# A hybrid decoder trunk on eight cores: the hand-written order of its steps set anew

## The chip, the cores and the metric

The kernel runs on all 8 cores of one Trainium2 chip (trn2). Time is device microseconds (us) of the slowest core. The work is split by batch and sequence: core c takes batch c // 4 and 1024 of the 4096 positions, with a halo of 512 positions before them that it computes again for itself, so that no core waits for another.

## The reference, cut to what matters

Four layers, each over 2 x 4096 positions of width 2048. One input projection feeds banded attention (16 heads of 64, 2 key heads, a window of 128, a sink per head, a shared relative bias) and a causal pooling mixer (windows 2, 4, 8, 16); each is multiplied by its own gate, and both go through one output projection. A gated embedding is added, and the sum is normalised.

```python
def hybrid_layer(x, p_i, ...):
    h = einsum('bsd,dc->bsc', x, w_in) + b_in
    q, k, v, g_attn, u_pool, g_pool = split(h)
    a = banded_sink_attention(q, k, v, sinks, bias_hqk, valid) * silu(g_attn)
    b = multiscale_pool(u_pool, w_pool, pool_scale) * silu(g_pool)
    mix = concatenate([a, b]) @ w_out
    ple = sigmoid(x @ w_gate_ple) * (p_i @ w_ple)
    return layer_norm(ALPHA * x + mix + ple, ln_gain, ln_bias)
```

## The kernel before, in words

**Passes.** A core goes through nine passes (PASSES, line 38), p0 to p8: three in layer 0, two in each later layer, over nb blocks of 128 positions with N = 128 nb columns: N is 512, 512, 384, 640, 640, 512, 640, 384, 640. Activations stand with channels on partitions and positions along the free axis. X holds the residual in f32, XB the same in bf16 for the matmuls, AB the gated branches, which are the input of the output projection.

**Chunks.** A pass is 66 chunks (SLOTS). A chunk is 16 weight blocks of 128 x 128 multiplied with N columns into one or two PSUM banks (line 488; V, with the operands the other way, lines 444 to 458). K and V are one chunk each, Q, GA (attention gate), U (pool input) and GP (pool gate) eight each, G (embedding gate) sixteen: 50 input chunks, sorted by `Pass.order`; then the 16 chunks O of the output projection. The weights of a chunk, 128 x 2048, come by a DMA that POOL issues (line 861) into a ring of four slots, WS: the DMA of a chunk waits until the chunk four places earlier has been multiplied. Chunk results rotate through PSUM banks 0 to 3.

**Small steps between the chunks.** An attention unit is one pair of heads (j, of 8) and one block (i, of nb): score matmul S (line 351), DVE adds the bias (751) and takes the maximum (757), ACT takes exponentials (569), DVE a reciprocal (770), POOL multiplies by it (909), PE transposes T (363), ACT copies the transposes to SBUF ("turn", 576), PE multiplies with the values, PV (379), and DVE multiplies a group of units by the gate into AB (777). The pool mixer: ACT writes U (555), POOL saves its last 16 columns for the next pass (926, step "save", 1.4 slots after the start of the chunk), DVE clears the part before the sequence where the first block is in the pass (668), sums (672, 678) and takes a difference (689), PE multiplies by a 256 x 256 map, M (403), DVE writes AB (704). The embedding: PE computes E (391), DVE multiplies by the gate (713) and adds to X (725); its input, PB, is loaded once a pass by POOL (line 895, step "p"), and a load may start only when the last E of the pass before has read the old one. M and E go through one PSUM bank, B_AUX, in pieces of at most 512 columns, so two pieces where N is 640. Last, POOL copies the last block of keys and values for the next pass (931, 933, step "carry"), after the last PV.

**The end of a pass.** For every O chunk d: DVE adds it to X (784, step "y"), ACT squares (583), DVE adds the result to a running sum SG (791, "sum_y") and its square to a running sum HP (797, "sum_sq"). Then ACT and DVE split both sums into two bf16 parts (590 "high", 802 "low"), PE multiplies them by ones (415, 416, step "stat"; placed in the V chunk of the next pass), DVE copies the means out (813, 817, 819) and runs 13 short steps, "chain" (826 to 841), to the reciprocal root; then DVE and ACT normalise the 16 row blocks (847, 849, 596, 599, step "ln"), spread over the next pass. SG and HP are also where the gates GA and GP are held.

**What sets the order.** `schedule` (line 102) gives every step a time in slots (one slot is one chunk) counted from the start of its pass, and sorts the steps of each engine by it. Each engine then runs its list strictly in that order, with semaphore waits for what a step needs. So the constants are not delays: they say only what stands before what in each of five queues (PE, ACT, DVE, POOL, and SP for DMAs). A step whose input isn't there yet holds up everything behind it in its queue. SP's queue holds the table of biases of each pair j (line 950, 4.5 slots before its first unit; two buffers) and, in layer 0, loads of X for the next pass by row block d, each of which waits until the embedding step of the same d has used the block in the pass before (line 962). The names of the diff: a unit's S stands at UNIT + 5.6 j + 5.6 i / nb, its T and PV follow TRANSPOSE and VALUES later; GATE, MIX, MAP, PLE place the GA, U, GP and G chunks among the others; EMBED and PRODUCT are the places of E and M after the start of their chunk, RESID that of the addition to X, SUM and DIFF those of the pool steps, SUM_Y, SUM_SQ and SQUARE those of the sums after an O chunk, STAT, CHAIN and APPLY those of the statistics. A list that is sorted by "t0 - 17" has its load of PB 17 slots before the pass that needs it.

Of the kernel before, what the change touches and what calls it, by code (L numbers as in the profile page):

```python
# [32 lines left out]

FIRST = 4
NEG = -1.0e30
RECIP, NORM, TRANSPOSE, VALUES = 0.9, 1.1, 1.9, 2.7
GATE = 4.4

PASSES = ((0, 1, 4), (0, 5, 4), (0, 9, 3), (1, 2, 5), (1, 7, 5), (2, 3, 4), (2, 7, 5), (3, 4, 3), (3, 7, 5))

# [29 lines left out]
class Pass:  # L70
# [18 lines left out]
    def order(self):  # L89

        want = [(0, "K", 0), (1, "V", 0), (2, "Q", 0)]
        for j in range(8):
            if j:
                want.append((5.6 * j - 0.9, "Q", j))
            want.append((5.6 * j + GATE, "GA", j))
        for g in range(4):
            want += [(11.5 * g + 3.2, "U", 2 * g), (11.5 * g + 5.2, "U", 2 * g + 1)]
            want += [(11.5 * g + 9.4, "GP", 2 * g), (11.5 * g + 11.4, "GP", 2 * g + 1)]
        want += [(3.9 + 3.0 * d, "G", d) for d in range(DC)]
        return [(name, k) for _, name, k in sorted(want)]  # L100


def schedule():

    tensor, scalar, vector, pool, sync = [], [], [], [], []
    for p in range(len(PASSES)):
        P = Pass(p)
        t0 = SLOTS * p
        last = p == len(PASSES) - 1
        order = P.order()  # L110
        for s, (name, k) in enumerate(order):
            t = t0 + s
            tensor.append((t, "chunk", p, name, k))
            pool.append((t - 2.95, "w", p, name, k))
            if name == "K":
                scalar.append((t + 1.05, "K", p, 0))
            elif name == "V":
                vector.append((t + 1.05, "V", p, 0))
            elif name == "Q":
                scalar.append((t + 1.05, "Q", p, k))  # L120
            elif name == "GA":
                scalar.append((t + 1.05, "GA", p, k))
                vector.append((t + 1.3, "GA", p, k))
            elif name == "U":
                scalar.append((t + 1.05, "U", p, k))
                if not P.heads_layer:
                    pool.append((t + 0.6, "restore", p, k))
                if not P.ends_layer:
                    pool.append((t + 1.4, "save", p, k))
                for a in range(k // 2 + 1):  # L130
                    vector.append((t + 1.3 + 0.12 * a, "sum", p, k, a))
                vector.append((t + 1.9, "diff", p, k))
            elif name == "GP":
                scalar.append((t + 1.05, "GP", p, k))
                vector.append((t + 1.3, "GP", p, k))
                if k % 2 == 0:
                    pool.append((t - 2.0, "wp", p, k // 2))
                for n, piece in enumerate(P.pieces):
                    tensor.append((t + 1.45 + 0.3 * n, "M", p, k, n))
                    vector.append((t + 1.55 + 0.3 * n, "M", p, k, n))  # L140
            elif name == "G":
                scalar.append((t + 1.05, "G", p, k))
                pool.append((t - 1.0, "we", p, k))
                for n, piece in enumerate(P.pieces):
                    tensor.append((t + 1.3 + 0.3 * n, "E", p, k, n))
                    vector.append((t + 1.4 + 0.3 * n, "E", p, k, n))
                vector.append((t + 1.85, "X", p, k))
        for j in range(8):
            sync.append((t0 + 3.3 + 5.6 * j - 4.5, "bias", p, j))
            if P.has_first:  # L150
                vector.append((t0 + 3.3 + 5.6 * j - 2.0, "mask", p, j))
            for i in range(P.nb):
                t = t0 + 3.3 + 5.6 * j + 5.6 * i / P.nb
                tensor.append((t, "S", p, j, i))
                vector.append((t + 0.12, "score", p, j, i))
                scalar.append((t + 0.3, "exp", p, j, i))
                vector.append((t + RECIP, "recip", p, j, i))
                pool.append((t + NORM, "norm", p, j, i))
                tensor.append((t + TRANSPOSE, "T", p, j, i))
                scalar.append((t + TRANSPOSE + 0.12, "turn", p, j, i))  # L160
                tensor.append((t + VALUES, "PV", p, j, i))
                if i + 1 == P.group_of(i)[1]:
                    vector.append((t + VALUES + 0.12, "AB", p, j, P.groups.index(P.group_of(i))))
        if not P.ends_layer:
            pool.append((t0 + 50.0, "carry", p))
        if P.heads_layer:
            sync.append((t0 - 10, "vb", p))
        pool.append((t0 - 17, "p", p))
        for d in range(DC):
            t = t0 + 50 + d  # L170
            tensor.append((t, "chunk", p, "O", d))
            pool.append((t - 2.95, "w", p, "O", d))
            vector.append((t + 1.05, "y", p, d))
            scalar.append((t + 1.2, "square", p, d))
            if d:
                vector.append((t + 1.3, "sum_y", p, d))
                vector.append((t + 1.5, "sum_sq", p, d))

        t = t0 + SLOTS
        scalar += [(t + 0.6, "high", p, 0), (t + 0.65, "high", p, 1)]  # L180
        vector += [(t + 0.75, "low", p, 0), (t + 0.8, "low", p, 1)]
        for n in range(3 if P.N > 512 else 2):
            tensor.append((t + 1.1 + 0.3 * n, "stat", p, n))
            vector.append((t + 1.2 + 0.3 * n, "stat", p, n))
        vector += [(t + 1.95 + 0.11 * n, "chain", p, n) for n in range(13)]
        for d in range(DC):
            at = t + 4.0 + (0.5 if last else 2.7) * d
# [13 lines left out]
def build_program(counts):  # L201
# [300 lines left out]
    def scalar(act):  # L502
        act.wait_ge(*dve_did["tables"])
        for step in to_scalar:
# [79 lines left out]
                    *act_did.of(("square", p, k)))  # L584
            elif what == "high":
                act.wait_ge(*dve_did["sum_sq", p, DC - 1])
                if not P.ends_layer:
                    act.wait_ge(*pool_did["save", p, 7])
                parts = (UU, UW)[k][:, 0:NMAX].bitcast(BF16)
# [262 lines left out]
    def gpsimd(pool):  # L852
# [19 lines left out]
        for step in to_pool:  # L872
            what = step[1]
            if what == "w":
                if step[2:] != (0, "K", 0):
                    weights(*step[2:])
            elif what == "wp":
                p, g = step[2:]
# [206 lines left out]
```

## Time and profile before

| what | value |
|---|---|
| three runs | 2848.16, 2850.09, 2964.0 us (median 2850.09) |
| the profiled execution | 2848.8 us |
| its span, first to last instruction, slowest core (core 7) | 2847.2 us |
| spans of the eight cores | 2825.3 to 2847.2 us |
| granted TensorE clock, mean of a core | 0.975 to 0.980 of 2.4 GHz |
| busy time PE, DVE, ACT, POOL | 2572.3, 1710.4, 1170.6, 816.8 us |

The profile is one execution, seen on the slowest core. PE is TensorE's matmuls, PEld its weight loads, DVE is VectorE, ACT ScalarE, POOL GpSimd, SP SyncE. "Idle before <- releaser" is the time in which an engine stood still before an instruction, with what ended the wait. psum, xb, ab, ws and so on are the kernel's tiles; L488 is line 488. Of the three runs the third, 2964.0 us, lies apart from the two others.

### The profile page before, as it was taken

The page shows a single profiled execution, that of the slowest core. Times are in us where ns is not written, and L with a number is a line of the kernel's source. Part 1 is how long each engine was busy: PE and PEld are TensorE (multiplying, and loading weights), DVE is VectorE, ACT ScalarE, POOL GpSimd, SP SyncE. Part 2 cuts the span into 40 slices and gives each one's busy share as a digit, 9 for nine tenths or more (in the row PEclk, how much of TensorE's full clock was granted, in tenths as well). Part 3 has the DMA queues.
Part 4 walks back from the last instruction along what each step waited for, and adds up shares of the span by engine and source line. Part 5 has one row for each costly group of instructions (what it writes and reads, how often), then busy time and mean ns, then how long its engine had stood idle before and what let it go on. Part 6 is the DMA issues. An engine that isn't in the chain of part 4 may idle for free.

```text
span 2847.2 us, 55497 instructions; the slowest of 8 cores (2825.3 to 2847.2 us)
## 1 busy us (share of the span) xinstructions
PE 2572.3 (90%) x17908; PEld 1426.5 (50%) x17908; DVE 1710.4 (60%) x3022; ACT 1170.6 (41%) x2533; POOL 816.8 (29%) x1499
## 2 busy tenths in 40 slices
PE   5988999998889999999999989999999888999992
PEld 3444444445545555555555444455555444555551
DVE  1545566556646666566665766566665665566657
ACT  1433155415523554145541455245541454254422
POOL 2333143314322332123331333123331333133310
PEclk9999999999999999999999999999999999999996
DMA  9998989899997665866668777866658798977672
GB/s 139 170 182 154 155 152 162 145 157 156 163 164 126 114 111 95 131 104 116 111 101 124 123 126 126 143 118 114 114 96 136 127 157 149 156 134 128 121 116 85
DMA packets 157045, 377.38 MB, mean 133 GB/s; under 512 B 19808, under 2 KB 74592, under 8 KB 156768
## 3 DMA queue, kind: packets, MB, share of 16 engines
q0 software_dynamic: 124368, 334.48, 72.9%
q1 hardware_dynamic: 32400, 39.35, 4.6%
q8 instruction: 156, 2.56, 0.4%
q14 instruction: 121, 0.99, 0.1%
HBM read 699.81 MB, written 8.39 MB: 249 GB/s over the span
## 4 chain that ended last, share of the span: by engine, by line
PE 64%; DVE 13%; issue 9%; DMA 6%; ACT 6%; POOL 1%; DVEq 1%; ACTq 0%; SPq 0%; POOLq 0%
PE psum L488 54%; DMA ws<-wO 4%; ACT sc L569 2%; DVE sc L751 2%; PE psum L379 2%; PE psum L363 2%; PE psum L391 2%; DMA bt<-bias 2%; DVE nm L757 2%; PE psum L351 2%; PE psum L458 1%; DVE x L847 1%; ACT tt L542 1%; PE psum L403 1%; DMA ws<-wA 1%
## 5 line engine op out<-in xcount | busy, mean ns | idle before, releaser
L488 PE MATMUL psum<-xb,ws 128*128 128x512 bf16 (+2 forms) x10448 | 1826.9, 320 | 5.4 <-ACT sc L569 2.4
L488 PEld LDWEIGHTS psum<-xb,ws 128*128 128x128 bf16 x10448 | 880.1, 98 | 682.6 <-issue 27.1
L488 PE MATMUL psum<-ab,ws 128*128 128x512 bf16 (+2 forms) x3328 | 545.7, 326 | 38.7 <-DMA ws<-wO 35.0
L569 ACT ACTIVATE sc<-sc,nm 128x257 bf16<-128x257 f32 x608 | 306.3, 507 | 590.2 <-DVE nm L757 587.7
L909 POOL TENSOR_SCALAR sc<-sc,rd 128x256 bf16<-128x256 bf16 x608 | 360.1, 597 | 545.0 <-DVE rd L770 520.8
L488 PEld LDWEIGHTS psum<-ab,ws 128*128 128x128 bf16 x3328 | 284.1, 99 | 297.1 <-issue 61.8
L861 POOL DMA_DIRECT2D ws<-wA x305 | 167.8, 550 | 641.0 <-PE psum L488 318.2
L583 ACT ACTIVATE tt<-x 128x640 f32<-128x640 f32 (+2 forms) x135 | 88.4, 655 | 460.1 <-DVE x L784 460.1
L751 DVE TENSOR_TENSOR sc<-psum,bt 128x512 f32<-128x512 f32 x304 | 208.3, 685 | 92.5 <-PE psum L351 91.8
L784 DVE SCALAR_TENSOR_TENSOR x<-psum,x 128x640 f32<-128x640 f32 (+2 forms) x144 | 103.8, 721 | 242.1 <-PE psum L488 242.1
L576 ACT ACTIVATE pt<-psum 128x512 bf16<-128x512 bf16 x304 | 178.7, 588 | 132.9 <-PE psum L363 132.2
L757 DVE TENSOR_REDUCE nm<-sc 128x2 f32<-128x514 f32 x304 | 209.5, 689 | 32.1 <-DVE sc L751 0.9
L713 DVE SCALAR_TENSOR_TENSOR tt<-tt,psum 128x512 f32<-128x512 f32 (+1 forms) x208 | 112.6, 542 | 150.9 <-PE psum L391 96.2
L861 POOL DMA_DIRECT2D ws<-wO x144 | 76.8, 534 | 404.2 <-PE psum L488 389.3
L363 PE MATMUL psum<-idb,sc 128*128 128x128 bf16 x1216 | 118.8, 221 | 39.2 <-POOL sc L909 32.8
L861 POOL DMA_DIRECT2D ws<-wG x144 | 80.0, 555 | 238.9 <-PE psum L488 158.1
L379 PE MATMUL psum<-pt,vv 128*128 128x128 bf16 x1216 | 117.4, 219 | 33.8 <-ACT pt L576 32.7
L599 ACT ACTIVATE x<-x,colst 128x640 f32<-128x640 f32 (+2 forms) x144 | 120.7, 838 | 45.7 <-DVE x L849 31.5
L363 PEld LDWEIGHTS psum<-idb,sc 128*128 128x128 bf16 x1216 | 84.3, 98 | 96.4 <-issue 56.1
L351 PE MATMUL psum<-kk,qb 128*128 128x512 bf16 x304 | 116.3, 383 | 16.8 <-DVE sc L751 11.6
L561 ACT ACTIVATE tt<-psum 128x640 f32<-128x640 f32 (+2 forms) x144 | 88.2, 612 | 97.8 <-PE psum L488 73.3
L379 PEld LDWEIGHTS psum<-pt,vv 128*128 128x128 bf16 x1216 | 83.3, 98 | 88.3 <-issue 50.9
(93 smaller groups left out, 2202.6 us busy)
## 6 DMA issues: line engine op xcount, KB each, us to landing
ws<-wA POOLq DMA_DIRECT2D x306, 512.0 KB, 6.6
ws<-wG POOLq DMA_DIRECT2D x144, 512.0 KB, 6.4
ws<-wO POOLq DMA_DIRECT2D x144, 512.0 KB, 7.1
bt<-bias SPq DMA_DIRECT2D x72, 256.0 KB, 6.6
we<-wE POOLq DMA_DIRECT2D x144, 64.0 KB, 4.9
x<-xT SPq DMA_DIRECT2D x32, 256.0 KB, 8.5
outT<-x SPq DMA_DIRECT2D x16, 320.0 KB, 2.2
wp<-wP POOLq DMA_DIRECT2D x36, 128.0 KB, 5.2
```

The source lines that it names most:

```text
L351: pe.matmul(bank(B_S).rearrange("p (a b) -> p a b", a=2), lhsT=QB[:, j % 2, 128 * i:128 * i + 128], rhs=KK[:, :, 128 * i:128 * i + 256], s ...
L363: mm = pe.transpose(out[:, 256 * h + 128 * k:256 * h + 128 * k + 128], probs[:, 128 * k:128 * k + 128], IDB[:, :])
L379: mm = pe.matmul(out, lhsT=VV[:, i + k, 64 * h:64 * h + 128], rhs=PT[:, b, 128 * n:128 * n + 128], start=(n == 0), stop=(n == 3))
L488: mm = pe.matmul(PS(base + lo, base + hi), lhsT=W[:, dc, :], rhs=src[:, lo:hi], start=(m == 0), stop=(m == DC - 1))
L569: act.activation(out=s.bitcast(BF16)[:, 0:257], in_=s[:, 0:257], func=AF.Exp, bias=NM[:, b, h:h + 1], accum_out=DEN[:, b, h:h + 1]).then_i ...
L576: act.activation(out=PT[:, u % 2, :], in_=bank(B_T).bitcast(BF16)[:, 0:512], func=AF.Copy).then_inc(*act_did.of(("turn", p, k, i)))
L599: act.activation(out=xs, in_=xs, func=AF.Identity, bias=col(l, C_B + k), scale=col(l, C_G + k)).then_inc(*act_did.of(("ln", p, k)))
L713: dve.scalar_tensor_tensor(out=t, in0=t, scalar=1.0, in1=bank(B_AUX, hi - lo), op0=ALU.add, op1=ALU.mult).then_inc(*dve_did.of(("E", p, k, ...
L751: dve.tensor_tensor(out=SC[:, b, :, 0:256].rearrange("p h (a b) -> p h a b", a=2), in0=bank(B_S).rearrange("p (h a b) -> p h a b", h=2, a= ...
L757: dve.tensor_reduce(out=NM[:, b, :], in_=SC[:, b, :, 0:257], axis=mybir.AxisListType.X, op=ALU.max, negate=True).then_inc(*dve_did.of(("sc ...
L861: pool.dma_start(out=WS[:, n % RING, :], in_=src).then_inc(*w_landed[n % RING].of(n))
L909: pool.tensor_scalar(out=probs, in0=probs, scalar1=RD[:, b, h:h + 1], scalar2=1.0, op0=ALU.mult, op1=ALU.mult).then_inc(*pool_did.of(("nor ...
```

## The change

All places of the schedule are given names and most get new values; two things outside the schedule change as well. Old to new: UNIT 3.3 to 3.35, TRANSPOSE 1.9 to 2.0, VALUES 2.7 to 3.0, GATE 4.4 to 4.35, MIX 3.2 to 2.8, MAP 9.4 to 9.9, PLE 3.9 to 3.3, SUM 1.3 to 1.75, DIFF 1.9 to 3.2, PRODUCT 1.45 to 1.5, EMBED 1.3 to 1.5, RESID 1.85 to 2.0, SUM_Y 1.3 to 1.35, SUM_SQ 1.5 to 1.1, STAT 1.1 to 1.05, CHAIN 0.11 to 0.035 (0.11 is kept in the last pass), APPLY 4.0 to 3.95; QUERY, RECIP, NORM and SQUARE keep theirs. The load of PB goes from 17 to 14.5 slots before its pass, the copy of keys and values from 50.0 to 51.4. "high" now waits for the last sum_y too, as the two sums change places. At the start POOL issues the weights of V in the middle of the loads of x, and no longer behind them.

```diff
-RECIP, NORM, TRANSPOSE, VALUES = 0.9, 1.1, 1.9, 2.7
-GATE = 4.4
+UNIT = 3.35
+RECIP, NORM, TRANSPOSE, VALUES = 0.9, 1.1, 2.0, 3.0
+QUERY, GATE = -0.9, 4.35
+MIX, MAP = 2.8, 9.9
+PLE = 3.3
+STAT, CHAIN, APPLY = 1.05, 0.035, 3.95
+SUM, DIFF, PRODUCT, RESID = 1.75, 3.2, 1.5, 2.0
+EMBED, SUM_Y, SUM_SQ, SQUARE = 1.5, 1.35, 1.1, 1.2
...
-                    vector.append((t + 1.3 + 0.12 * a, "sum", p, k, a))
-                vector.append((t + 1.9, "diff", p, k))
+                    vector.append((t + SUM + 0.12 * a, "sum", p, k, a))
+                vector.append((t + DIFF, "diff", p, k))
...
-                    tensor.append((t + 1.3 + 0.3 * n, "E", p, k, n))
-                    vector.append((t + 1.4 + 0.3 * n, "E", p, k, n))
-                vector.append((t + 1.85, "X", p, k))
+                    tensor.append((t + EMBED + 0.3 * n, "E", p, k, n))
+                    vector.append((t + EMBED + 0.1 + 0.3 * n, "E", p, k, n))
+                vector.append((t + RESID, "X", p, k))
...
         if not P.ends_layer:
-            pool.append((t0 + 50.0, "carry", p))
+            pool.append((t0 + 51.4, "carry", p))
...
-        pool.append((t0 - 17, "p", p))
+        pool.append((t0 - 14.5, "p", p))
...
             if d:
-                vector.append((t + 1.3, "sum_y", p, d))
-                vector.append((t + 1.5, "sum_sq", p, d))
+                vector.append((t + SUM_Y, "sum_y", p, d))
+                vector.append((t + SUM_SQ, "sum_sq", p, d))
...
-        vector += [(t + 1.95 + 0.11 * n, "chain", p, n) for n in range(13)]
+        vector += [(t + STAT + 0.85 + (0.11 if last else CHAIN) * n, "chain", p, n) for n in range(13)]
...
             elif what == "high":
                 act.wait_ge(*dve_did["sum_sq", p, DC - 1])
+                act.wait_ge(*dve_did["sum_y", p, DC - 1])
...
-        pool.dma_start(out=WS[:, 0, :], in_=wA_d[0, 0]).then_inc(*w_landed[0].of(0))
-        for q in range(4):
+        def first_x(q):
...
+        weights(0, "K", 0)
+        first_x(0)
+        first_x(1)
+        weights(0, "V", 0)
+        first_x(2)
+        first_x(3)
```

## Rows read from the trace of the kernel before

**Rows 1.** The page: span, and busy time of PE with its share.
```profile
span 2847.2 us, 55497 instructions; the slowest of 8 cores (2825.3 to 2847.2 us)
...
PE 2572.3 (90%) x17908; PEld 1426.5 (50%) x17908; DVE 1710.4 (60%) x3022; ACT 1170.6 (41%) x2533; POOL 816.8 (29%) x1499
```

**Rows 2.** Windows p0 to p3, p7: length; PE, PEld, DVE, ACT, POOL; PEclk, DMA share, GB/s.
```profile
44.00:338.00 294.00, 271.52 (x1578) 134.23 (x1579) 150.04 (x282) 99.01 (x240) 88.61 (x164) 0.98 0.96 166
338.00:622.00 284.00, 265.30 (x1453) 127.61 (x1451) 176.32 (x301) 125.50 (x276) 94.69 (x173) 0.99 0.89 154
622.00:863.00 241.00, 208.38 (x1356) 122.29 (x1355) 146.58 (x276) 105.72 (x236) 78.76 (x143) 0.96 0.96 160
863.00:1213.00 350.00, 336.12 (x2658) 197.73 (x2655) 212.11 (x390) 147.24 (x319) 93.79 (x177) 1.00 0.68 114
...
2206.00:2461.00 255.00, 215.12 (x1373) 125.77 (x1374) 158.52 (x309) 108.34 (x234) 79.18 (x144) 0.94 0.89 150
```

**Rows 3.** Waits of PE, whole span: total us, times, longest us.
```profile
PE psum L488 <- DMA ws<-wO: 35.0, 20, 5.7
PE psum L363 <- POOL sc L909: 32.8, 23, 3.5
PE psum L379 <- ACT pt L576: 32.7, 28, 2.5
...
PE psum L415 <- DVE uw L802: 14.2, 7, 5.6
PE psum L403 <- DVE rd L770: 12.5, 9, 3.1
PE psum L351 <- DVE sc L751: 11.6, 6, 3.6
PE psum L391 <- DVE tt L713: 10.6, 13, 1.7
```

**Rows 4.** Waits of all engines, whole span: three of POOL and DVE.
```profile
DVE x L784 <- PE psum L488: 242.1, 144, 8.2
...
POOL pb L895 <- PE psum L391: 74.4, 8, 12.2
...
DVE uu L668 <- POOL uh L926: 33.7, 21, 3.6
```

**Rows 5.** Timeline at the start of O in p3: start us, us, what, idle before.
```profile
1137.48 0.75 POOL L895 DMA_DIRECT2D pb<-pT  x1 [12.23 <-PE psum L391]
1138.23 0.55 POOL L861 DMA_DIRECT2D ws<-wO  x1
...
1145.43 14.82 PE L488 MATMUL psum<-ab,ws 128*128 128x512 bf16 x95 [2.54 <-DMA ws<-wO]
```

**Rows 6.** Timeline in p5: one PV that waits.
```profile
1671.81 0.92 ACT L599 ACTIVATE x<-x,colst 128x640 f32<-128x640 f32 x1
1672.63 0.58 ACT L576 ACTIVATE pt<-psum 128x512 bf16<-128x512 bf16 x1
...
1673.36 0.38 PE L379 MATMUL psum<-pt,vv 128*128 128x128 bf16 x4 [2.32 <-ACT pt L576]
```

**Rows 7.** Timeline from p6 to p7: last sum, statistics, V, first units.
```profile
2203.27 0.82 DVE L797 TENSOR_TENSOR hp<-hp,tt 128x640 f32<-128x640 f32 x1
...
2206.84 0.38 PE L415 MATMUL psum<-uu,ones 128*128 128x512 bf16 x1 [2.07 <-DVE uw L802]
...
2215.82 0.69 DVE L645 TENSOR_TENSOR vv<-psum,vbt 128x512 bf16<-128x512 f32 x1 [3.23 <-PE psum L458]
...
2228.16 0.58 PE L351 MATMUL psum<-kk,qb 128*128 128x512 bf16 x1 [3.62 <-DVE sc L751]
```

**Rows 8.** Windows after the statistics of p3 and of p6: as rows 2.
```profile
1216.00:1222.00 6.00, 5.33 (x86) 4.83 (x85) 2.57 (x5) 0.00 (x0) 0.02 (x1) 1.00 0.25 50
...
2208.30:2215.50 7.20, 6.57 (x65) 5.81 (x66) 2.34 (x6) 0.00 (x0) 0.00 (x0) 0.59 0.31 62
```

**Rows 9.** Timeline at the start of p0: the first matmul of V.
```profile
44.23 1.86 PE L458 MATMUL psum<-ws,ab 128*128 128x128 bf16 x16 [10.12 <-DMA ws<-wA]
```

More of the change, by code:

```diff
@@ L93, in order @@
             if j:
-                want.append((5.6 * j - 0.9, "Q", j))
+                want.append((5.6 * j + QUERY, "Q", j))
             want.append((5.6 * j + GATE, "GA", j))
         for g in range(4):
-            want += [(11.5 * g + 3.2, "U", 2 * g), (11.5 * g + 5.2, "U", 2 * g + 1)]
-            want += [(11.5 * g + 9.4, "GP", 2 * g), (11.5 * g + 11.4, "GP", 2 * g + 1)]
-        want += [(3.9 + 3.0 * d, "G", d) for d in range(DC)]
+            want += [(11.5 * g + MIX, "U", 2 * g), (11.5 * g + MIX + 2.0, "U", 2 * g + 1)]
+            want += [(11.5 * g + MAP, "GP", 2 * g), (11.5 * g + MAP + 2.0, "GP", 2 * g + 1)]
+        want += [(PLE + 3.0 * d, "G", d) for d in range(DC)]
         return [(name, k) for _, name, k in sorted(want)]
@@ L138, in schedule @@
                 for n, piece in enumerate(P.pieces):
-                    tensor.append((t + 1.45 + 0.3 * n, "M", p, k, n))
-                    vector.append((t + 1.55 + 0.3 * n, "M", p, k, n))
+                    tensor.append((t + PRODUCT + 0.3 * n, "M", p, k, n))
+                    vector.append((t + PRODUCT + 0.1 + 0.3 * n, "M", p, k, n))
             elif name == "G":
@@ L144, in schedule @@
                 for n, piece in enumerate(P.pieces):
-                    tensor.append((t + 1.3 + 0.3 * n, "E", p, k, n))
-                    vector.append((t + 1.4 + 0.3 * n, "E", p, k, n))
-                vector.append((t + 1.85, "X", p, k))
+                    tensor.append((t + EMBED + 0.3 * n, "E", p, k, n))
+                    vector.append((t + EMBED + 0.1 + 0.3 * n, "E", p, k, n))
+                vector.append((t + RESID, "X", p, k))
         for j in range(8):
-            sync.append((t0 + 3.3 + 5.6 * j - 4.5, "bias", p, j))
+            sync.append((t0 + UNIT + 5.6 * j - 4.5, "bias", p, j))
             if P.has_first:
-                vector.append((t0 + 3.3 + 5.6 * j - 2.0, "mask", p, j))
+                vector.append((t0 + UNIT + 5.6 * j - 2.0, "mask", p, j))
             for i in range(P.nb):
-                t = t0 + 3.3 + 5.6 * j + 5.6 * i / P.nb
+                t = t0 + UNIT + 5.6 * j + 5.6 * i / P.nb
                 tensor.append((t, "S", p, j, i))
@@ L173, in schedule @@
             vector.append((t + 1.05, "y", p, d))
-            scalar.append((t + 1.2, "square", p, d))
+            scalar.append((t + SQUARE, "square", p, d))
             if d:
-                vector.append((t + 1.3, "sum_y", p, d))
-                vector.append((t + 1.5, "sum_sq", p, d))
+                vector.append((t + SUM_Y, "sum_y", p, d))
+                vector.append((t + SUM_SQ, "sum_sq", p, d))
         t = t0 + SLOTS
@@ L182, in schedule @@
         for n in range(3 if P.N > 512 else 2):
-            tensor.append((t + 1.1 + 0.3 * n, "stat", p, n))
-            vector.append((t + 1.2 + 0.3 * n, "stat", p, n))
-        vector += [(t + 1.95 + 0.11 * n, "chain", p, n) for n in range(13)]
+            tensor.append((t + STAT + 0.3 * n, "stat", p, n))
+            vector.append((t + STAT + 0.1 + 0.3 * n, "stat", p, n))
+        vector += [(t + STAT + 0.85 + (0.11 if last else CHAIN) * n, "chain", p, n) for n in range(13)]
         for d in range(DC):
-            at = t + 4.0 + (0.5 if last else 2.7) * d
+            at = t + (4.0 if last else APPLY) + (0.5 if last else 2.7) * d
             vector.append((at, "ln", p, d))
@@ L874, in gpsimd @@
             if what == "w":
-                if step[2:] != (0, "K", 0):
+                if step[2:] not in ((0, "K", 0), (0, "V", 0)):
                     weights(*step[2:])
```

## The prediction, on record before the change was run

> **What bounds the kernel now.** I read the page first: PE is busy for 2572.3 of 2847.2 us [rows 1], so the change, which removes no work, can only win what is left of 275 us of standing still, and what a low clock costs. Next the windows by pass [rows 2]. They give the length of a slot, a pass over 66: 284 / 66 = 4.30 us where N is 512, 350 / 66 = 5.30 where it is 640, 241 / 66 = 3.65 where it is 384. PE's idle time is 19 us in p1, 33 in p2, 14 in p3 and 40 in p7: the narrow passes suffer most, since their slots are short while the steps between chunks keep much of their latency. The same rows carry a second limit. The DMA engines are busy for 0.96 x 294 = 282 us of p0, 0.96 x 241 = 231 of p2, 0.89 x 255 = 227 of p7, but only 0.68 x 350 = 238 of p3. If a pass needs some 230 us of DMA whatever its length, p0 and p2 can shrink by about 10 us each, p7 by up to 28, and the others are free. Then PE's waits [rows 3]. They fall into three kinds: weights of the first O chunks, T and PV which wait for POOL or ACT, and pieces of E, M and S which wait for DVE. Last, timelines around one case of each [rows 5 to 7, 9].
>
> **The start of O.** In p3 POOL stands at the load of PB for 12.23 us until the last E has been multiplied; the weights of the third O chunk are issued behind it, at 1138.23, and PE waits for them until 1145.43 [rows 5]. Eight such loads hold POOL for 74.4 us [rows 4]. In the new order the load stands 2.5 slots later, at slot 51.5, behind the weights of five O chunks; the last E piece stands at 50.8, so the load hardly waits. The copy of keys and values moves too, from 50.0 to 51.4; the last PV is at 50.03 at the latest, so it finds its input ready. Behind both are only weights for chunk O5 and later, whose ring slots come free after that. PE's waits at L488 for wO are 35.0 us in 20 [rows 3]; eight of them are the one behind the load of PB, up to 5.7 us; the rest are short, in the narrow passes, where the DMA engines have no air [rows 2], and may stay. I leave 5 us and take 30 off. Bounds: 15, if the queue has another blocker, and 35.
>
> **PV and T.** PV waits 32.7 us in 28, T 32.8 us in 23 [rows 3]. In the case of p5 the turn is behind two normalising steps on ACT, ends at 1673.21, and PV waited 2.32 us for it [rows 6]. PV now stands 0.3 slot later against its unit, 0.2 later against its T: 1.29 and 0.86 us at N = 512. A mean wait is 32.7 / 28 = 1.17 us, so a shift of that size takes most short waits and part of the long ones: 18 us off, bounds 8 and 28. T goes 0.1 slot later, 0.37 to 0.53 us, against a mean of 32.8 / 23 = 1.43: 23 x 0.4 = 9. DVE also gives something: the pool sums stood at 1.3 and the halo copy that they wait for at 1.4, so DVE stood for 33.7 us in 21 waits [rows 4], with scores and reciprocals behind it. At 1.75 that is gone. I take 13 off for T in all, bounds 3 and 25.
>
> **Pass starts.** After the statistics DVE runs one chain step, then waits 3.23 us for V [rows 7] with the other twelve behind it, and the first score behind those: PE's second S waits 3.62 us. With CHAIN at 0.035 four more chain steps stand ahead of V, inside that wait. Waits of this kind are 11.6 us in 6 [rows 3]: 8 off, bounds 0 and 12.
>
> **E and M.** Second pieces wait 10.6 us for E's own first piece and 12.5 us for DVE, held at a reciprocal [rows 3]. E stands 0.2 slot later, M 0.05: I take 8 off, bounds 0 and 20.
>
> **The start.** V's weights wait behind the loads of x: 10.12 us of PE idle [rows 9]. They now come after two of four loads, which pushes the rest of x back by one load of half a megabyte, 0.524 MB / 166 GB/s = 3.2 us at p0's rate [rows 2]. So V starts some 6 us sooner, but the weights of Q and U land no earlier: 4 off, bounds 0 and 6.
>
> **What it adds.** sum_sq now comes before sum_y, so DVE waits for ACT's square after each O chunk, with sum_y and the next y queued behind it. A step of ACT on 640 columns is at most 0.92 us [rows 6]. That is covered: DVE waits 242.1 us for PE at y in 144 times [rows 4], 1.7 us each, and a chunk of 640 columns, 16 x 640 / 2.4 GHz = 4.27 us, holds three DVE steps of 0.82 [rows 7] and the square, 3.4 us. Without that cover each chunk would cost the excess. At the end of a pass it is not covered: the last sum_y, as long as the sum_sq of rows 7, 0.82 us at 640 columns, now follows the last sum_sq, "high" waits for it, and "low" and the statistics wait for "high". The statistics also stand 0.05 slot earlier, which shows as more wait. Seven waits for them are 14.2 us now [rows 3]; nine pass ends at 0.82 scaled by width (0.66 at 512, 0.49 at 384) make 6.2, and with the 0.05 slot 7 us; bounds 4, if the two ends without a wait now have room, and 31 with the clock, below. Behind the waiting "high" on ACT stand its second half and the keys of the next pass, which are needed two slots later. The third attention gate of a 640-column pass stands at 22.05 on ACT and the multiplication that must free its buffer at 22.15 on DVE: an inversion that was not there, 4 passes, about 0.5 us each, 2 us, bounds 0 and 8. What else moves has slack: in the new list every reader of U, DF, TT and HP stands over 0.9 slot behind what it needs. In SP's queue the bias of pair 5 in p0 was behind a load of x that needs the embedding step of row block 6; that chunk moves from slot 24 to 22, the others by less, so this gives at most 3 us, inside T's bounds.
>
> **The sum.** Off: 30 + 18 + 13 + 8 + 8 + 4 = 81. Waits in a row of five queues partly come back: PE is early at the next one. I give back a third of the 47 of the middle terms, 16, which also keeps p0 and p2 within what the DMA share allows. Fewer stops also raise the clock: p7 has 0.94 where p3 has 1.00 [rows 2], 0.06 x 255 = 15 us; I take 5 of it. Net: 81 - 16 + 5 - 7 - 2 = 61 us. From the profiled execution, 2848.8 us (the span and 1.6 around it), that is 2788; its time is 1.3 us below the median shown. I predict 2788.
>
> A rule that speaks against part of this: after the statistics of p6, with stops of 2.07 us and shorter ones, the granted clock is 0.59 over 7.2 us, much of it at 1.2 GHz, a loss of 0.41 x 7.2 = 3 us, while after those of p3 it stays at 1.00, 2.4 GHz [rows 8]. The Trainium skill, "TensorE: Matmul & The Clock Gate", section "A second HAM failure mode: psum-queue depth-cycling", says that short idles between groups of matmuls make the clock fall and rise again and so cost more than themselves. By that rule the longer wait for the statistics could cost its 3 us at each boundary; p6 agrees, p3 does not. It is the second rival.
>
> **Rivals.** First: the waits come back. T, PV, E, M and S share ACT and DVE, whose order between them is as accidental as before; then only the start of O, the start and a third of the rest count: 2848.8 - 30 - 4 - 16 + 9 = 2808. For it: PV's waits are due to whatever stands before the turn on ACT [rows 6], and that list is reshuffled too. Against it: DVE's blocked time falls.
>
> Second, slower: the late sums. Place: V's chunk at eight boundaries; price 0.9 us of wait, 3 us at a low clock [rows 8] and 2 us for the first scores behind them, 8 x 5.9 = 47, and 1 at the end. It decides once the clock falls at nearly every boundary and the middle terms come back whole, so that only the start of O and the start are won: 2848.8 + 48 - 30 - 4 = 2863. For it the boundary after p6; against it that after p3, where V ran at full clock [rows 8].
>
> Third: more. If the DMA share is elastic, nothing comes back and the clock gives all 15: 2848.8 - 81 - 15 + 9 = 2762, and some of what p2 and p7 still stand, together 73 us, on top: about 2750. The Trainium skill, "Perfetto Trace Analysis", section "Roofline", gives 358 GB/s of HBM for a core; by an estimate from it a pass of 66 weights of 1.05 MB needs 193 us, below p2's 231. The trace has the engines busy 0.96 of p2 at 160 GB/s [rows 2], so the share is kept for the forecast.
>
> That the change doesn't do what it says can be excluded: all lists are sorted by these numbers.
>
> **How the numbers follow.** Forecast 0.57, the range of its own 2766 to 2805; waits come back 0.31; slower 0.04; more 0.08. Two per cent, about what a measurement of this kernel can tell from no change, is 57 us: 2793. Of the forecast's 0.57 some 0.45 lies below that, and the third rival: faster 0.53. Slower by over 2% would need 2907: 0.02. Within 2%: 0.45. The range for 8 in 10 goes from near the third rival to beyond the first: 2755 to 2822.
>
> **What would show it.** Right: no wait of PE on wO over 1 us outside p2 and p7, POOL's 74.4 us at PB near nothing; PV's waits at about 15 us; first matmul of V near 38 us; the wait for the statistics near 20 us. Wrong: PV and T still over 50 us together (the first rival), a granted clock near 0.6 after several boundaries (the second), or new waits of PE on ACT's gates.

## The result and the profile after

The changed kernel takes 2724.4 us (median of four runs, 2723.3 to 2724.6) against 2850.8 for the kernel before on the same chip: 0.956 of it, with an interval of 0.954 to 0.958, so 126 us less. The forecast was 2788, the range 2755 to 2822: the direction holds, the gain is twice the 61 us forecast, and the time lies under the range, beyond even the third rival's 2750. Executions in which one die shows a lower clock, and which take some per cent longer for it, are left out of all comparisons here.

The page, against [rows 1]: the span, and the engines' busy times.

```profile
span 2723.1 us, 55515 instructions; the slowest of 8 cores (2704.5 to 2723.1 us)
...
PE 2547.3 (94%) x17908; PEld 1423.8 (52%) x17908; DVE 1706.4 (63%) x3022; ACT 1174.6 (43%) x2533; POOL 808.6 (30%) x1499
```

The number of matmuls is the same. PE now stands still for 2723.1 - 2547.3 = 175.8 us where it was 274.9, so 99 us less, and it is busy for 25 us less. (The busy time differs little from core to core: 2563 to 2574 us before and 2543 to 2547 now, on the cores of which all matmuls are recorded.)

The windows by pass, p0 to p3 and p7, with the columns of [rows 2].

```profile
37.37:324.56 287.19, 268.37 (x1586) 131.78 (x1585) 151.63 (x282) 103.15 (x243) 89.85 (x168) 0.99 1.00 172
324.56:591.73 267.17, 262.36 (x1445) 128.92 (x1444) 176.01 (x300) 126.20 (x276) 95.16 (x173) 0.99 0.98 163
591.73:829.99 238.26, 209.89 (x1375) 122.85 (x1373) 148.81 (x280) 107.04 (x238) 80.58 (x143) 0.98 1.00 164
829.99:1161.71 331.72, 329.88 (x2638) 195.42 (x2636) 208.26 (x386) 145.81 (x315) 91.97 (x177) 1.00 0.72 118
2105.48:2343.35 237.87, 211.81 (x1394) 123.92 (x1393) 161.01 (x313) 110.27 (x238) 82.53 (x145) 0.98 0.98 163
```

Read the first number after the colon, and the DMA share, the last but one. p2 is now 238 us long with its DMA engines always busy, p0 287 likewise, p7 238 at 0.98: three passes have come down onto the DMA limit that the prediction took from [rows 2], near 0.72 x 331.7 = 239 us where N is 384 or 640. p0, p2 and p7 got 7, 3 and 17 us shorter, where the prediction allowed about 10, about 10 and up to 28. That the DMA engines set the length of these passes is argued and not shown: no run took load off them, and of the 28 us that PE still stands in p2, 13.5 are waits for weights and the rest short waits for POOL, DVE and ACT. p3, with a share of 0.72, has little left on PE either, 331.7 - 329.9 = 2 us.

PE's waits over the whole span, as [rows 3]: total us, times, longest.

```profile
PE psum L422 <- DVE uw L810: 20.6, 7, 6.6
PE psum L495 <- DMA ws<-wA: 15.5, 16, 5.8
PE psum L370 <- POOL sc L923: 14.4, 13, 3.0
PE psum L495 <- DMA ws<-wO: 13.2, 15, 2.6
...
PE psum L358 <- DVE sc L759: 1.6, 2, 1.1
...
PE psum L398 <- DVE tt L721: 0.9, 5, 0.2
...
PE psum L410 <- DVE rd L778: 0.7, 1, 0.7
```

The lines have shifted by seven or eight: T's L363 is L370 here, E's L391 is L398, M's L403 is L410, S's L351 is L358, the statistics' L415 is L422. PV (L379 before, now L386) has no line left: 32.7 us in 28 waits became none. E's 10.6 became 0.9, M's 12.5 became 0.7, S's 11.6 became 1.6, T's 32.8 became 14.4, wO's 35.0 became 13.2. Only the statistics wait longer, 20.6 for 14.2, and waits for wA at these chunks grew from 1.3 to 15.5, as the DMA share lets one expect. All rows of PE in this view add to 231 us before and 131 after: 100 of the 126. One core is shown; on the mean of the eight cores they add to 222 and 124, and a single row can differ more (T's wait for POOL is 21.8 to 32.8 us before, core by core). Most of what is left is the 25 us of PE's busy time. The mean granted clock of this core against that of before, 0.983 for 0.977, is about 0.006 x 2723 = 16 us of them by an estimate. For some 10 us I have no cause.

Two other engines' waits, against [rows 4].

```profile
DVE hp L805 <- ACT tt L590: 132.5, 135, 1.4
...
DVE x L792 <- PE psum L495: 97.1, 125, 4.3
...
DVE uu L676 <- POOL uh L940: 5.6, 7, 1.4
```

DVE's wait at the pool sums fell from 33.7 to 5.6 us. POOL's 74.4 us at the load of PB has no line any more. With sum_sq ahead of sum_y DVE now waits 132.5 us for ACT's square (6.4 before), and in return 97.1 us instead of 242.1 for the O chunk itself; PE waits for the addition to X only 1.9 us in all. So the prediction's "that is covered" holds inside the O chunks.

### The profile page after: what moved, and what is told of

Its sections match the earlier page's. It is cut to its first block, busy times and chain, and to the rows that moved or that the text cites. A ratio compares the mean times of both kernels' runs of the same rounds, so it can differ in the third digit from the quotient of the medians.

```text
span 2723.1 us, 55515 instructions; the slowest of 8 cores (2704.5 to 2723.1 us)
## 1 busy us (share of the span) xinstructions
PE 2547.3 (94%) x17908; PEld 1423.8 (52%) x17908; DVE 1706.4 (63%) x3022; ACT 1174.6 (43%) x2533; POOL 808.6 (30%) x1499
## 4 chain that ended last, share of the span: by engine, by line
PE 77%; DMA 8%; DVE 7%; issue 5%; ACT 2%; POOL 1%; DVEq 0%; SPq 0%; ACTq 0%; POOLq 0%
PE psum L495 66%; DMA ws<-wO 2%; DMA ws<-wA 2%; PE psum L370 2%; PE psum L386 2%; PE psum L358 2%; PE psum L398 2%; DMA ws<-wG 1%; PE psum L410 1%; PE psum L465 1%; DMA bt<-bias 1%; DVE x L855 1%; DVE sc L759 1%; DVE nm L765 1%; ACT sc L576 1%
## 5 line engine op out<-in xcount | busy, mean ns | idle before, releaser
L495 PE MATMUL psum<-xb,ws 128*128 128x512 bf16 (+2 forms) x10448 | 1824.9, 319 | 29.6 <-DMA ws<-wA 15.5
L495 PE MATMUL psum<-ab,ws 128*128 128x512 bf16 (+2 forms) x3328 | 536.1, 322 | 16.2 <-DMA ws<-wO 13.2
L923 POOL TENSOR_SCALAR sc<-sc,rd 128x256 bf16<-128x256 bf16 x608 | 352.4, 587 | 378.3 <-DVE rd L778 364.1
L765 DVE TENSOR_REDUCE nm<-sc 128x2 f32<-128x514 f32 x304 | 209.5, 689 | 32.8 <-DVE sc L759 1.8
L805 DVE TENSOR_TENSOR hp<-hp,tt 128x640 f32<-128x640 f32 (+2 forms) x135 | 97.5, 722 | 132.5 <-ACT tt L590 132.5
L792 DVE SCALAR_TENSOR_TENSOR x<-psum,x 128x640 f32<-128x640 f32 (+2 forms) x144 | 103.8, 721 | 98.0 <-PE psum L495 97.1
L370 PE MATMUL psum<-idb,sc 128*128 128x128 bf16 x1216 | 117.6, 219 | 16.8 <-POOL sc L923 14.4
L358 PE MATMUL psum<-kk,qb 128*128 128x512 bf16 x304 | 115.1, 379 | 5.7 <-DVE tmp L702 2.6
L370 PEld LDWEIGHTS psum<-idb,sc 128*128 128x128 bf16 x1216 | 84.6, 98 | 67.3 <-issue 25.0
L386 PE MATMUL psum<-pt,vv 128*128 128x128 bf16 x1216 | 117.4, 219 | 0.1
```

The lines of the kernel that those rows point to most:

```text
L358: pe.matmul(bank(B_S).rearrange("p (a b) -> p a b", a=2), lhsT=QB[:, j % 2, 128 * i:128 * i + 128], rhs=KK[:, :, 128 * i:128 * i + 256], s ...
L370: mm = pe.transpose(out[:, 256 * h + 128 * k:256 * h + 128 * k + 128], probs[:, 128 * k:128 * k + 128], IDB[:, :])
L386: mm = pe.matmul(out, lhsT=VV[:, i + k, 64 * h:64 * h + 128], rhs=PT[:, b, 128 * n:128 * n + 128], start=(n == 0), stop=(n == 3))
L495: mm = pe.matmul(PS(base + lo, base + hi), lhsT=W[:, dc, :], rhs=src[:, lo:hi], start=(m == 0), stop=(m == DC - 1))
L765: dve.tensor_reduce(out=NM[:, b, :], in_=SC[:, b, :, 0:257], axis=mybir.AxisListType.X, op=ALU.max, negate=True).then_inc(*dve_did.of(("sc ...
L923: pool.tensor_scalar(out=probs, in0=probs, scalar1=RD[:, b, h:h + 1], scalar2=1.0, op0=ALU.mult, op1=ALU.mult).then_inc(*pool_did.of(("nor ...
```

## The experiments

Each kernel is put together from the old and the new constants; "alone" is the kernel before with one part new, "taken back" is the changed kernel with one part old. Differences of parts alone are against the kernel before, those of parts taken back against the changed one.

**The loads alone.**

```diff
-            pool.append((t0 + 50.0, "carry", p))
-        pool.append((t0 - 17, "p", p))
+            pool.append((t0 + 51.4, "carry", p))
+        pool.append((t0 - 14.5, "p", p))
```

> The kernel before with one part of the change alone: the load of the embedding input 14.5 instead of 17 slots before its pass and the copy of keys and values at 51.4 instead of 50.0. Theory A (a wait that goes from one place of a queue is gone for good, parts add up): PE's waits of 35 us for output weights fall by 24 to 30, and the time with them, 25 to 30 us below before. Rival B (waits come back at the next place, and only all parts together win): 5 to 15 us below before, with longer waits for weights or for T and PV in the same passes.

Measured: 2816.6 us, 0.9895 (0.9878 to 0.9912), 30.0 us off, the term of the forecast. The waits for wO went from 35.0 to 9.5 us on the two cores profiled, and from 32.4 to 10.9 on the mean of the eight cores, so 22 less. The mean granted clock rose from 0.9770 to 0.9796, some 7 us by an estimate (0.0026 x 2810). T's waits for POOL did not change, 25.6 and 25.3 us on the mean: in POOL's list all normalising steps of a pass stand ahead of the load of PB. So the wait gave less than its 30, and the clock made up for it.

**The attention units alone, then taken back.**

```diff
-RECIP, NORM, TRANSPOSE, VALUES = 0.9, 1.1, 1.9, 2.7
+RECIP, NORM, TRANSPOSE, VALUES = 0.9, 1.1, 2.0, 3.0
```

> The kernel before with TRANSPOSE 2.0 and VALUES 3.0 alone. Theory A: PE's waits for PV (32.7 us) vanish, those for T fall by a third, nothing else grows: 40 to 45 us below before. Rival B: PV's waits shrink by half and T's stay, as both hang on what stands before them on ACT and DVE: 10 to 20 us below before. A third reading, that the places of the DVE steps (pool sums, embedding) are what freed T and PV: 0 to 10 us.

> The kernel after with TRANSPOSE and VALUES back at 1.9 and 2.7. Theory A: 40 to 45 us above after, PV's waits back at some 30 us. Rival B (parts are needed together): more than what the part alone wins, 60 us or more. If the other parts had already freed ACT and DVE: under 20 us.

Measured: alone 2832.4 us, 0.994 (0.992 to 0.996), 17 us off; taken back 2735.1, 11 us more than the changed kernel (14 by the ratios to the kernel before, 0.961 for 0.956). PE's waits at PV in the kernel with this part alone:

```profile
PE psum L386 <- ACT pt L583: 6.8, 10, 1.3
```

26 of PV's 32.7 us are gone by this part, yet without it PV stands for only 10 in all: something else in the change relieves the same wait. And the units alone are worth 17 us and not the 27 put on them (18 for PV, 9 for T), as E stood longer in this run, 30 us in all at L398 where it was 22.

**The places of the pool and embedding steps on DVE, alone.**

```diff
-1.3 (sum)  1.9 (diff)  1.45 (M)  1.85 (X)  1.3 (E)
+SUM, DIFF, PRODUCT, RESID = 1.75, 3.2, 1.5, 2.0
+EMBED = 1.5
```

> The kernel before with the later places of the pool and embedding steps alone (SUM 1.75, DIFF 3.2, PRODUCT 1.5, RESID 2.0, EMBED 1.5). Theory A: PE's waits in E and M (38 us) fall to under 10, those for T by some 5: 30 to 35 us below before. Rival B: 5 to 10 us, as the second pieces still wait for a DVE that is held at a reciprocal.

Measured: 0.9882 (0.986 to 0.990), 34 us off, where the forecast had 12 for these edits (8 for E and M, 4 of T's 13). PE's waits at PV and E in this kernel:

```profile
PE psum L386 <- ACT pt L583: 17.9, 20, 2.0
PE psum L398 <- DVE tt L721: 9.6, 6, 2.0
```

PV's wait halved, although no constant of PV or of its turn was touched. E, whose own places moved, got little: 22 us in all became 13. M even lost, 16.6 us in all became 20.3, of which 10.2 are now waits for the pool's difference (L697, L705), whose place went from 1.9 to 3.2. What these edits freed is DVE. It had stood at three kinds of steps for an input from POOL or ACT, with scores and reciprocals behind it. Before, it stood 33.7 us at pool sums for POOL's copy [rows 4], and two more rows, at E for its gate and at pool sums for U:

```profile
DVE tt L713 <- ACT tt L561: 34.9, 36, 2.0
...
DVE uw L672 <- ACT uu L555: 32.0, 27, 2.5
```

With the DVE places alone new:

```profile
DVE uu L676 <- POOL uh L939: 9.6, 10, 2.4
...
DVE tt L721 <- ACT tt L568: 6.3, 9, 1.8
...
DVE uw L680 <- ACT uu L562: 5.8, 10, 1.3
```

Together, 101 us of DVE's waits became 22. The prediction counted the first of the three rows, for T, and not the two others.

**The places of the input chunks and UNIT, alone.**

```diff
-UNIT (3.3)  GATE = 4.4  U at 3.2  GP at 9.4  G at 3.9
+UNIT = 3.35
+QUERY, GATE = -0.9, 4.35
+MIX, MAP = 2.8, 9.9
+PLE = 3.3
```

> The kernel before with the places of the chunks and of the units' start alone (UNIT, GATE, MIX, MAP, PLE). Theory A2 (formed after the first four runs: what was mis-sized are the steps that DVE stood at, and the parts add up; loads 30, DVE places 33, units 11 to 17, so about 48 us are still to be found): the chunk places bring 10 to 25 us, through fewer waits of ACT and DVE at gates and pool steps. Rival B2: they bring nothing or lose by themselves (up to 10 us above before), and the 48 us come from the statistics and chain.

Measured: 2821.5 us, 0.9894 (0.988 to 0.991), 30 us off. The prediction had priced this at 2 us of loss. PE's waits:

```profile
PE psum L386 <- ACT pt L583: 14.3, 19, 2.3
PE psum L398 <- DVE tt L721: 11.9, 17, 1.4
```

Again PV, which isn't named in the edit, has lost half of its wait. In all, E went from 22.0 to 13.7 us and M from 16.6 to 7.5, while T's waits for POOL rose from 25.6 to 34.5 on the mean of the eight cores. The theory that the gain comes from later T and PV falls short here, and the next runs divide this part.

> The kernel before with the embedding gate chunks placed 0.6 slot earlier (PLE 3.3) alone; the first of two halves of the chunk places, which together brought 30 us. Theory C (the chunks' results reach ACT at other places, so that turn and the gates no longer stand behind each other; both halves count): 10 to 20 us below before, with PV's, E's and M's waits of 72 us down to some 55. Rival D (all comes from the pool chunks): 0 to 5 us.

> The kernel before with the pool input chunks 0.4 slot earlier and the pool gate chunks 0.5 later (MIX 2.8, MAP 9.9) alone. Theory C: 10 to 20 us below before. Rival D: 25 to 30 us below, M's waits of 16.6 us under 8.

> The kernel before with GATE, MIX, MAP and PLE but the old UNIT. If UNIT carries it: 5 to 8 us below before, the sum of the two parts measured. If the three chunk places win only together: 22 to 30 us below.

> The kernel before with UNIT 3.35 and GATE 4.35 alone; GATE by itself changes no place in the list of chunks, so this is the shift of all attention units by 0.05 slot against everything else. If UNIT carries the chunk places' 30 us: 20 to 25 us below before. If the chunk places win only together: 0 to 6 us.

Measured: PLE alone 1.0002 (0.999 to 1.0013), nothing; MIX and MAP alone 0.998 (0.997 to 0.999), 6 us off; all chunk places with the old UNIT 0.9985 (0.9965 to 1.0006), which can't be told from nothing; UNIT with GATE 0.994 (0.992 to 0.996), 17 us off. GATE by itself changes no place in the list of chunks. So most of the 30 us hang on UNIT, that is on 0.05 slot, 0.2 us; the rest comes only together with it. (The chunk places with the old UNIT did take 13 us out of PE's waits, 222 to 209 on the mean of the eight cores, but the mean granted clock was 0.974 for 0.977, some 8 us by an estimate. Why it was lower there is open.)

What a shift of 0.2 us can do is seen at one unit of p5. ACT in the kernel before, timeline, columns as [rows 6]:

```profile
1682.58 0.52 ACT L569 ACTIVATE sc<-sc,nm 128x257 bf16<-128x257 f32 x1 [4.38 <-DVE nm L757]
...
1683.59 0.91 ACT L596 ACTIVATE xb<-x,colst 128x640 bf16<-128x640 f32 x1
1684.59 0.92 ACT L599 ACTIVATE x<-x,colst 128x640 f32<-128x640 f32 x1
1685.41 0.67 ACT L539 ACTIVATE hp<-psum,colst 128x512 f32<-128x512 f32 x1
1685.98 0.68 ACT L542 ACTIVATE tt<-psum,hbias 128x512 f32<-128x512 f32 x1
1686.55 0.59 ACT L576 ACTIVATE pt<-psum 128x512 bf16<-128x512 bf16 x1
```

The same unit with UNIT and GATE alone new:

```profile
1669.58 0.92 ACT L604 ACTIVATE xb<-x,colst 128x640 bf16<-128x640 f32 x1 [2.71 <-DVE x L857]
1670.59 0.92 ACT L607 ACTIVATE x<-x,colst 128x640 f32<-128x640 f32 x1
1671.42 0.67 ACT L546 ACTIVATE hp<-psum,colst 128x512 f32<-128x512 f32 x1
1671.99 0.68 ACT L549 ACTIVATE tt<-psum,hbias 128x512 f32<-128x512 f32 x1
1672.56 0.51 ACT L576 ACTIVATE sc<-sc,nm 128x257 bf16<-128x257 f32 x1
...
1673.55 0.58 ACT L583 ACTIVATE pt<-psum 128x512 bf16<-128x512 bf16 x1
```

And the PV of this unit, before and with UNIT and GATE alone new (two kernels, one line each):

```profile
1687.29 0.38 PE L379 MATMUL psum<-pt,vv 128*128 128x128 bf16 x4 [1.88 <-ACT pt L576]
```

```profile
1674.27 0.38 PE L386 MATMUL psum<-pt,vv 128*128 128x128 bf16 x4 [0.17 <-ACT pt L583]
```

Before, the exponential stood at the head of ACT's queue and waited 4.38 us for its maximum; two normalising steps and two read-outs of a chunk (L539, L542), 3.2 us of work, stood behind it, and then ahead of the turn. With UNIT 0.05 later the exponential sorts behind those four: they run first (the first of them now waits 2.71 us for its own input), the exponential finds its input without a wait, and the turn follows it at once. The order of the turn among the chunk's steps did not change; what changed is that the step with the longest wait no longer stands ahead of work that could run sooner. Sorting the constants of both versions shows how often it happens: with UNIT alone, 30 exponentials go behind a gate's read-out they stood ahead of.

The same exchange reaches M through DVE. In p4, before, ACT's exponential waits 3.33 us with the read-out of a pool gate behind it; DVE's multiplication by this gate waits for that read-out, DVE's copy of M's first piece to AB comes behind it, and PE's second piece of M waits for the copy:

```profile
1356.15 0.83 DVE L655 SCALAR_TENSOR_TENSOR hp<-tt,hp 128x640 f32<-128x640 f32 x1 [3.56 <-ACT tt L542]
```

```profile
1357.99 0.37 PE L403 MATMUL psum<-df,wp 128*128 128x128 bf16 x2 [3.07 <-DVE rd L770]
```

The same two steps with UNIT and GATE alone new:

```profile
1346.86 0.83 DVE L663 SCALAR_TENSOR_TENSOR hp<-tt,hp 128x640 f32<-128x640 f32 x1 [0.91 <-ACT tt L549]
```

```profile
1348.69 0.27 PE L410 MATMUL psum<-df,wp 128*128 128x128 bf16 x2 [0.34 <-DVE rd L778]
```

The row of PE names the reciprocal (rd), the step that DVE ended last before it, but that one takes 0.16 us; what DVE had stood at was the gate. PE's waits at M and E under this name were 12.5 and 9.7 us before and are 5.3 and 1.0 with UNIT and GATE alone, 16 us less, more than the 12 of PV (32.7 to 20.4). In return T's waits for POOL rose from 25.6 to 34.7 us on the mean of the eight cores, which isn't traced further. It isn't all of the story: the PV of [rows 6] still waited 2.31 us in this run, and none at all in the changed kernel.

**Taking these two parts back, and both alone together.**

> The kernel after with the pool and embedding steps back at their old places, once more, since one undisturbed run of it stood at 2776 us and alone the same places brought 33 us to the kernel before. If the parts add up: 30 to 37 us above after. If the DVE places are needed by the others: 45 to 55 us above after, with E's, T's and PV's waits all back in part.

> The kernel after with UNIT, GATE, MIX, MAP and PLE at their old values. If parts add up: 25 to 33 us above after. If they are needed by the others, as the DVE places were: 45 us or more above. If what they free is freed by the others too: under 15.

> The kernel before with the DVE places and the chunk places together. Sum of the two alone: 33 + 30 = 63 us below before, about 2786. Need for each other: 75 us or more, about 2770. Overlap, since both freed the same waits of PV: 45 us, about 2804.

Measured: without the DVE places 2777.6 us, 53 more than the changed kernel (in a first run, e7, 2776.2, a single time without an interval); without the chunk places and UNIT 2748.9, 25 more (by the ratios to the kernel before these are 56 and 26); both on the kernel before 0.9785 (0.974 to 0.983), 61 us off, near the 34 + 30 of each alone. The E rows of the changed kernel without the DVE places, and of both together on the kernel before:

```profile
PE psum L398 <- DVE tt L721: 18.8, 15, 3.8
```

```profile
PE psum L398 <- DVE tt L721: 0.8, 4, 0.2
```

E is where the parts need each other. Over all its releasers it waits 22.0 us before, 13.0 with the DVE places alone, 13.7 with the chunk places alone, and 0.8 with both. M needs both, too: 16.6 us before, 20.3 with the DVE places alone, 7.5 with the chunk places alone, 5.3 with both, since the later difference alone leaves M 0.3 slot behind it at the narrowest, where that was 1.55, and the chunk places make it 1.3. PV is where the parts cover each other: 26, 15 and 18 us by units, DVE places and chunk places alone, 59 together of 33 that are there.

**The ends of the passes.** STAT, CHAIN, APPLY and the order of the sums alone, CHAIN alone, and the order of the sums taken back.

```diff
-STAT (1.1)  CHAIN (0.11)  APPLY (4.0)  sum_y at 1.3  sum_sq at 1.5
+STAT, CHAIN, APPLY = 1.05, 0.035, 3.95
+SUM_Y, SUM_SQ = 1.35, 1.1
```

> The kernel before with STAT, CHAIN, APPLY and the exchange of the two sums alone. Theory A2: the earlier chain takes 8 to 15 us off at the first scores of each pass and the exchange of the sums puts 7 on: 0 to 8 us below before. Rival B2: 20 to 40 us below before. If the clock falls at the boundaries: above before.

> The kernel before with CHAIN 0.035 alone. The prediction has 8 us for this and a loss of 7 for the exchange of the sums; the two with STAT and APPLY measured 15 to 20 us below before. If the chain carries it all and the exchange costs what the wait for the statistics shows (6 us more): 20 to 25 us below before. If the exchange is what brings it: 5 to 8 us.

> The kernel after with the old order of the two sums (sum_y before sum_sq). The prediction has the exchange at 7 us of loss, so 5 to 9 us below after, with PE's wait for the statistics down from 30 us to some 23. If the exchange buys something in the output chunks, as it was not seen to: at or above after.

> The kernel after, unchanged, as the measure for the next run: 2724 us, ratio to before 0.954 to 0.958.

> The kernel after with the old order of the two sums, sum_y before sum_sq. If the exchange is the loss that the prediction has: 4 to 8 us below the kernel after of the same call, with the wait for the statistics 5 to 6 us shorter. If the exchange brings something in the kernel after: above it.

Measured: all alone 0.9938 (0.991 to 0.996), 18 us off; CHAIN alone 0.9969 (0.995 to 0.998), 9 off, S's waits from 16.9 to 8.5 us. With the old order of the sums, 2720.2 and 2720.4 us in a first run, too few for an interval; in a second, on the same chip as the changed kernel, 2715.2 to 2717.8 us against 2724.7 to 2726.0: 0.9535 (0.952 to 0.955) and 0.9563 (0.955 to 0.958) of the kernel before. The exchange costs some 8 us, and the kernel without it beats both. Its wait for the statistics, to be read beside the 20.6 of the changed kernel:

```profile
PE psum L422 <- DVE uw L810: 14.9, 7, 5.7
```

These 6 us are not what the time gains, as other waits, wO's first, are longer in return: on the mean of the eight cores all of PE's rows add to 121 us without the exchange and 123 with it, in the same run. The mean granted clock is 0.9850 without it and 0.9828 with it, some 6 us by an estimate, and so the larger part.

## Why the prediction was wrong

**What held.** The start of O: 30 forecast, 30.0 measured alone, though to the point by luck, since the waits on wO gave 22 and the clock some 7; in the changed kernel the waits on wO of over 1 us lie in p2 and p7, but for one of 1.9 us in p0. The chain: 8 forecast, 8.8 measured. The late sums: 7 forecast with the 0.05 slot, 8 measured for the exchange, and the wait for the statistics is at 20.6 us as said; but of the 8 the waits give about 2 and the clock some 6, where the forecast had put all 7 on the wait. V's first matmul stands at 37.37 us, "near 38 us". The boundary from p6 to p7 shows two of these, against [rows 7]:

```profile
2104.25 0.83 DVE L805 TENSOR_TENSOR hp<-hp,tt 128x640 f32<-128x640 f32 x1 [1.05 <-ACT tt L590]
2105.18 0.82 DVE L799 TENSOR_TENSOR sg<-sg,x 128x640 f32<-128x640 f32 x1
...
2108.75 0.38 PE L422 MATMUL psum<-uu,ones 128*128 128x512 bf16 x1 [3.05 <-DVE uw L810]
...
2126.37 0.38 PE L358 MATMUL psum<-kk,qb 128*128 128x512 bf16 x1 [1.11 <-DVE sc L759]
```

sum_y (L799) stands last, 0.82 us long, and the statistics wait 3.05 us for 2.07; in return the second S waits 1.11 for 3.62.

**The step that failed: "What else moves has slack".** The prediction looked for readers that now stand ahead of their input, and the chunk places with UNIT came out at 2 us of loss. They gain 30 alone. (A loss from the inverted gates may be in PE's waits for ACT at chunks, which went from 4.0 to 7.5 us.) Having slack to its own input is not enough in an ordered queue: a step that is early for its input stops everything sorted behind it, and 0.05 slot is enough to exchange two neighbours. The same mistake stands in "E and M", 8 us, and in the 4 us of DVE's part in T: the DVE places gain 34 alone. Their effect was sized by the waits of E and M and by one of three rows in which DVE stands, 33.7 us of 101; half of PV's wait came with it. And "DVE, held at a reciprocal" was a misreading of [rows 3]: in the case shown from p4 DVE was held by a gate that ACT had not read out, behind an exponential that waited.

**The units were sized too high.** "PV and T" had 18 for PV and 9 for T by the slots; alone they give 17 in all. PV's row lost more than forecast, 26 us, and E and others took some of it back.

**"I give back a third of the 47" was wrong for the whole.** The parts alone add up to 30.0 + 17.3 + 33.6 + 30.3 + 17.7 = 128.9 us, beside 126 for all of them. That is no proof that they are independent: they cover each other on PV and need each other on E, and the two happen to cancel. One part alone does see waits come back (the units at E); with all parts in place there is no wait for them to come back to.

**The start** was put at 4 us; the trace shows V 6.9 us sooner, but the first S at 55.45 where it was 56.16, so 0.7. Between them PE waits 5.82 us for the weights of Q, which starts at 48.58 where it was 51.50, and from 48.5 to 52 the granted clock is 0.50, which is 1.2 GHz, where Q ran at 1.00 before: by an estimate 0.50 x 3.5 = 2 us of what had been won are lost again. It was not run by itself. **The clock** was put at 5 us, and the mean granted clock speaks for about 16.

**The rivals.** The first, waits come back, is excluded: PV and T together wait 14 us in the rows shown. The third, more, was the right direction, and at 0.08 too unlikely; it, too, stopped short, as it left the chunk places at 2 us of loss and the DVE places at 12 off. Its condition, an elastic DMA share, was not met: the share rose to 1.00 in p0 and p2, and these got only 7 and 3 us shorter. The second had its mechanism and not its price. The clock after the statistics of p3, as [rows 8]:

```profile
1164.00:1168.00 4.00, 2.53 (x16) 1.40 (x17) 1.39 (x2) 0.35 (x1) 0.00 (x0) 0.67 0.64 120
1168.00:1174.00 6.00, 6.00 (x75) 6.00 (x73) 4.29 (x7) 0.00 (x0) 0.00 (x0) 0.65 0.00 1
```

It is 1.00 in the row of before. PE stood 2.2, 0.8 and 0.5 us here, and then V runs at 0.65, much of it at 1.2 GHz: 0.35 x 6 = 2 us lost in the second window and 0.33 x 4 = 1.3 in the first. Windows of 5 and 6 us after p0, p1, p4 and p6 show 0.76, 0.66, 0.66 and 0.72, so the fall that [rows 8] have after p6 and not after p3 is now at five boundaries (before, the core of [rows 8] has 1.00 after p0, p1 and p4). Added up over these windows, with the 4 us ahead of the one after p4, also at 0.66, that is some 12 us by an estimate, of which 3 were there before, against 100 us of waits gone. The rule quoted in the prediction from the Trainium skill, "TensorE: Matmul & The Clock Gate", section "A second HAM failure mode: psum-queue depth-cycling", now agrees with p3 too, at 0.65; what it costs here stayed small.

**What stays open.** STAT and APPLY were not run by themselves: the four ends of passes together give 9 us more than CHAIN, although the exchange of sums in them costs 8 in the changed kernel; whether STAT and APPLY bring that, or the exchange costs nothing beside the old places, isn't settled. The rows lean to the first: with all four the wait for the statistics is longer there too, 21.1 us for 14.2, while S goes on from 8.5 to 5.8 us, and M and E behind the reciprocal from 22.2 to 15.5. Which single one of the DVE places carries the 34 us was not tried, nor the start, and 10 of the 126 us have no cause.

## What to carry to other kernels

In a queue that runs strictly in order, a small shift of a sort key is a swap and not a delay: list which neighbours it exchanges, and price each by what the step now in front waits for and by what stands behind it. Look for the wait of an engine off the critical path that has ready work behind it (here 4.38 us of ACT at an exponential): it shows up elsewhere, as the short wait of the bound engine at an instruction that no edit names. When parts act on one wait, measure them alone and taken back: the two differ by what they cover and by what they need of each other (34 us alone, 53 taken back, for the DVE places).

## What the hardware showed that I had not expected

The DMA engines can be at a share of 1.00 through a whole pass of 238 us and 164 GB/s, and PE then still runs through 88% of it (209.89 of 238.26 us), with waits on weights of up to 2.6 us. And 0.9 us more of stop went with a lower clock after p3. In the changed kernel the stops at the statistics are 2.21, 0.81 and 0.52 us from 1164.14 on, and the clock is 0.67 and then 0.65 until 1174. Over the 12 us from the first statistics matmul of this boundary its eight cores show 0.72 to 0.86, all of them; in a second profile of the same kernel, with the same first stop, five of eight do and three stay at 1.00. With the old order of the sums the first stop is 1.34 us, and seven of eight cores stay at 1.00; before, with 1.23 us, seven of eight too. So the fall goes with the longer stop here, but not on every core. The one core of the old order that falls, to 0.86, has stops of 1.34, 0.81 and 0.52 us from 1160.77 on, and shows 0.76 and then 1.00 in these two windows:

```profile
1164.00:1168.00 4.00, 3.63 (x53) 3.67 (x54) 2.84 (x6) 0.00 (x0) 0.00 (x0) 0.76 0.07 12
1168.00:1172.00 4.00, 4.00 (x46) 2.82 (x44) 3.58 (x6) 0.00 (x0) 1.05 (x2) 1.00 0.02 6
```
